# Scattering the expert results with an add onto cleared rows, one expert at a time

**Trace summary.** The page is one execution under the profiler, slowest core; times in us unless marked ns, Lnnn a source line. Parts: engine busy times, 40 slices in busy tenths (PEclk is TensorE's granted clock), DMA queues, the critical chain, the costliest instruction groups (busy, mean ns, idle before and its releaser), DMA issues.

```text
span 1093.2 us, 19671 instructions
## 1 busy us (share of the span) xinstructions
PE 1060.0 (97%) x8116; PEld 693.8 (63%) x8116; DVE 439.5 (40%) x1092; ACT 281.0 (26%) x610; POOL 130.7 (12%) x167
## 2 busy tenths in 40 slices
PE   8999999999999999999999999999999999997987
PEld 6899999999976766888754433444434444443323
DVE  5414433343158756888864421212211111111156
ACT  7212223211127863223121111111111111111114
POOL 1002210002100000000011121121111112021110
PEclk9999999999999999999999999999999999999999
DMA  7215482624133006112989999999999999999987
GB/s 257 75 40 169 133 280 65 230 58 136 59 107 108 3 28 245 67 78 105 408 352 403 401 421 420 419 419 421 419 419 420 419 418 420 419 417 420 420 321 289
DMA packets 78894, 292.65 MB, mean 268 GB/s; under 512 B 10610, under 2 KB 35338, under 8 KB 53906
## 3 DMA queue, kind: packets, MB, share of 16 engines
q1 hardware_dynamic: 62674, 247.09, 56.9%
q0 software_dynamic: 14960, 40.03, 10.3%
q10 hardware_dynamic: 1168, 4.23, 1.0%
HBM read 274.29 MB, written 32.07 MB: 280 GB/s over the span
## 4 chain that ended last, share of the span: by engine, by line
PE 79%; DMA 11%; SPq 5%; DVE 3%; ACT 1%; issue 1%; DVEq 0%; ACTq 0%
PE psum L1302 14%; PE psum L928 9%; PE psum L930 8%; DMA expert_w<-in_w_up 8%; PE psum L929 8%; PE psum L1360 6%; PE psum L1316 5%; SPq L787 5%; PE psum L1062 3%; PE psum L1064 3%; PE psum L1063 3%; PE psum L1343 2%; DMA y_tile<-y_rows 2%; PE psum L1013 2%; PE psum L1286 2%; PE psum L1029 1%
## 5 line engine op out<-in xcount | busy, mean ns | idle before, releaser
L1302 PE MATMUL psum<-expert_w,xT 128*64 128x512 f32 x512 | 228.4, 599 | 10.1 <-DMA expert_w<-in_w_up 9.9
L1304 PE MATMUL psum<-expert_w,xT 128*64 128x512 f32 x512 | 228.6, 599 | 0.0
L928 PE MATMUL psum<-h_hi,w_hi 128*128 128x344 f32 (+2 forms) x576 | 185.8, 323 | 3.1 <-DVE h_lo L1825 3.0
L930 PE MATMUL psum<-h_hi,w_lo 128*128 128x344 f32 (+2 forms) x576 | 184.0, 319 | 0.0
L929 PE MATMUL psum<-h_lo,w_hi 128*128 128x344 f32 (+2 forms) x576 | 183.9, 319 | 0.0
L1302 PEld LDWEIGHTS psum<-expert_w,xT 128*64 128x64 f32 x512 | 68.9, 138 | 145.9 <-issue 143.6
L1360 PE MATMUL psum<-expert_w,hT 128*64 128x512 f32 x512 | 116.9, 598 | 0.9 <-DVE hT L2421 0.9
L928 PEld LDWEIGHTS psum<-h_hi,w_hi 128*128 128x128 f32 x576 | 108.2, 188 | 5.6 <-DVE h_lo L1825 3.9
L930 PEld LDWEIGHTS psum<-h_hi,w_lo 128*128 128x128 f32 x576 | 108.3, 188 | 0.0
L929 PEld LDWEIGHTS psum<-h_lo,w_hi 128*128 128x128 f32 x576 | 108.2, 188 | 0.0
L2409 DVE TENSOR_TENSOR hid<-psum,silu_gate 64x512 f32<-64x512 f32 x32 | 21.9, 683 | 199.2 <-ACT silu_gate L1664 188.9
(11 more groups left out here) (337 smaller groups left out, 1400.0 us busy)
## 6 DMA issues: line engine op xcount, KB each, us to landing
expert_w<-in_w_gate SPq DMA_DIRECT2D x64, 1024.0 KB, 25.8
expert_w<-in_w_up SPq DMA_DIRECT2D x64, 1024.0 KB, 27.9
expert_w<-in_w_down SPq DMA_DIRECT2D x64, 1024.0 KB, 27.4
w_raw<-in_w_in SPq DMA_DIRECT2D x24, 512.0 KB, 4.0
y_tile<-y_rows SPq DMA_DIRECT2D x16, 512.0 KB, 13.9
kv<-in_cache_k POOLq DMA_DIRECT2D x24, 256.0 KB, 4.1
kv<-in_cache_v POOLq DMA_DIRECT2D x24, 256.0 KB, 4.7
x_tile<-in_x_prompt SPq DMA_DIRECT2D x8, 512.0 KB, 5.6
```

What stands on the lines that cost most here:

```text
L928: mm(ps, wh[:, k, :], h_hi[:, k, cols], start=(k == 0), stop=False)
L930: ins = mm(ps, wl[:, k, :], h_hi[:, k, cols], start=False, stop=(k == KD - 1))
L1302: mm(bank(0)[0:HEAD, :], xT[:, k, 0:HEAD], up[:, k, :], start=(k == 0), stop=(k == KD - 1), skip_group_check=True)
L1304: ins = mm(bank(0)[HEAD:P, :], xT[:, k, 0:HEAD], gate[:, k, :], start=(k == 0), stop=(k == KD - 1), skip_group_check=True)
```

**Timings so far.**

| what | value |
|---|---|
| median of 3 runs | 1094.42 us (1093.81 to 1095.13) |
| span of the profiled execution | 1093.2 us |
| TensorE busy | 1060.0 us (97%) |
| VectorE busy | 439.5 us (40%) |
| ScalarE busy | 281.0 us (26%) |
| GpSimd busy | 130.7 us (12%) |
| moved by DMA | 292.65 MB, mean 268 GB/s |
| of it on the software queue (GpSimd's) | 40.03 MB, 10.3% of the time of 16 engines |
| HBM read, written | 274.29 MB, 32.07 MB |

**Computes.**

```python
def _moe(x, w_rg, b_rg, w_re, b_re, w_gate, w_up, w_down):
    ...
    gates = jax.nn.softmax(top_v, axis=-1) * jnp.take_along_axis(p_group, g_sel[:, None], axis=1)
    e_flat = (g_sel[:, None] * EXPERTS_PER_GROUP + top_i).reshape(-1)
    ...
    def expert_block(args):
        xb, e = args
        hid = jax.nn.silu(xb @ w_gate[e]) * (xb @ w_up[e])
        return hid @ w_down[e]
    ybuf = lax.map(expert_block, (xbuf.reshape(n_blocks, MOE_BLOCK, D), block_e)).reshape(-1, D)
    out = jax.ops.segment_sum(gate_s[:, None] * ybuf[dest].astype(jnp.float32), tok_s, num_segments=T)
```

**Patch.**

`y_rows` grows by 1,032 + 128 spare rows, and all of its rows are cleared (25 stores of zeros in place of 9, three for each of nine weight tiles of the input projection). The index of an unused slot names a spare piece, one for each partition, in place of an index past the end. Head and tail scatters add to what lies in DRAM, and an expert's scatters are issued once those of the expert before have landed.

```diff
+YROWS = 3 * NTOK + P
+CLEARS = -(-YROWS // P)
...
-        tok, tok + NTOK, np.full((P, 1), EPS), p // HEAD, p // TAIL,
+        tok, tok + NTOK, np.full((P, 1), EPS), p // HEAD, p // TAIL, 2 * NTOK + 1 + (p + HEAD) % P,
+        2 * NTOK + 1 + p,
...
-        y_d = nc.dram_tensor("y_rows", [2 * NTOK, D], F32, kind="Internal").ap()
+        y_d = nc.dram_tensor("y_rows", [YROWS, D], F32, kind="Internal").ap()
...
-                if t == CLEAR_AT:
-                    for c in range(NT):
-                        sp.dma_start(y_d[P * c:P * c + rows(c), :], a["zeros"][0:rows(c), :]).then_inc(y_cleared, 16)
+                if CLEAR_AT <= t < CLEAR_AT + 9:
+                    for c in range(3 * (t - CLEAR_AT), min(3 * (t - CLEAR_AT) + 3, CLEARS)):
+                        n = min(P, YROWS - P * c)
+                        sp.dma_start(y_d[P * c:P * c + n, :], a["zeros"][0:n, :]).then_inc(y_cleared, 16)
...
-                vec.tensor_scalar(d_with_last, turned, 0.0, DROP, ALU.is_equal, ALU.mult)
+                for part, spare in enumerate((spare_half, spare_quarter)):
+                    vec.tensor_scalar(both(d_with_last)[:, part, :], both(turned)[:, part, :], 0.0, spare,
+                                      ALU.is_equal, ALU.mult)
...
             def send_head(idx, sent, y_head=y_head):
 
                 gp.indirect_dma_start(y_halves, bass.IndirectOffsetOnAxis(ap=idx, axis=0), y_head, None,
-                                      bounds_check=4 * NTOK - 1, oob_is_err=False).then_inc(sent, 16)
+                                      bounds_check=2 * YROWS - 1, oob_is_err=True,
+                                      compute_op=ALU.add).then_inc(sent, 16)
 
             def send_tail(idx, sent):
 
                 gp.indirect_dma_start(y_quarters, bass.IndirectOffsetOnAxis(ap=idx, axis=0), y_tail, None,
-                                      bounds_check=8 * NTOK - 1, oob_is_err=False).then_inc(sent, 16)
+                                      bounds_check=4 * YROWS - 1, oob_is_err=True,
+                                      compute_op=ALU.add).then_inc(sent, 16)
...
-                    pool.wait_ge(y_cleared, 16 * NT)
+                    pool.wait_ge(y_cleared, 16 * CLEARS)
                     pool.wait_ge(sorted_in, 2)
...
                     n = b - 2
+                    if n >= 1:
+                        if n < NE - 1:
+                            pool.wait_ge(first.sent, 16 * n)
+                        else:
+                            pool.wait_ge(second_last_sent, 16)
+                        pool.wait_ge(first.tail_sent, 16 * tails[n])
                     if heavy[n]:
                         pool.wait_ge(first.tail_out, 2 * tails[n] + 2)
                         send_tail(column_of_block(n, sidx_t, smid_t), first.tail_sent)
```

More of the change, by code:

```diff
@@ L140, in program @@
         keep = Pack(0, XRES)
-        cst = keep("cst", [4 * P + 2 * NT + 3])
+        cst = keep("cst", [4 * P + 2 * NT + 5])
         gout = keep("gout", [KD])
@@ L163, in program @@
         eps = cst[:, 4 * P + 2 * NT:4 * P + 2 * NT + 1]
-        half_of, quarter_of = (cst[:, 4 * P + 2 * NT + i:4 * P + 2 * NT + i + 1] for i in (1, 2))
+        half_of, quarter_of, spare_half, spare_quarter = (
+            cst[:, 4 * P + 2 * NT + i:4 * P + 2 * NT + i + 1] for i in (1, 2, 3, 4))
         ssq_x, std_x, rst_x = stat[:, 0:9], stat[:, 9:18], stat[:, 18:27]
@@ L2164, in rows_of, with dests_of @@
                 follow(vec.tensor_tensor(row, row, drop, ALU.add))
-            def dests_of(tab, dest, drop, follow):
-                follow(vec.tensor_scalar(drop, tab, 0.0, DROP, ALU.is_equal, ALU.mult))
+            def dests_of(tab, dest, drop, spare, follow):
+                follow(vec.tensor_scalar(drop, tab, 0.0, spare, ALU.is_equal, ALU.mult))
                 follow(vec.scalar_tensor_tensor(out=dest, in0=tab, scalar=-1.0, in1=drop, op0=ALU.add, op1=ALU.add))
@@ L2397, in table_further @@
                 over_step(vec.tensor_copy(gidx[:, FIRST:NCOL], o_tab[:, 0, :]))
-                for part, (pieces, piece, idx) in enumerate(((2, half_of, sidx), (4, quarter_of, sidx_t))):
-                    dests_of(bank(5 + part)[:, 0:OVER], o_tab[:, 1, :], o_tab2, over_step)
+                for part, (pieces, piece, spare, idx) in enumerate(((2, half_of, spare_half, sidx), (4, quarter_of, spare_quarter, sidx_t))):
+                    dests_of(bank(5 + part)[:, 0:OVER], o_tab[:, 1, :], o_tab2, spare, over_step)
                     over_step(piece_of(o_tab[:, 0, :], o_tab[:, 1, :], pieces, piece))
```

**Effect.** The kernel now needs 2.9% more time.

The changed kernel takes 1126.37 us (median of 4 runs, 1124.33 to 1127.67) against 1094.12 us for the kernel before in the same comparison: ratio 1.0293, 95% interval 1.0278 to 1.0309. It is slower by 32 us; 1122 us, between 1099 and 1148, was predicted. The profiled execution's span is 1122.4 us, 29.2 us longer than before; it belongs to the fastest of the four runs (1124.33 us).

What follows compares the result with a forecast made beforehand. The prediction took the full DMA engines to bound the kernel while weights stream. To 1094.4 us it added 6 for spare rows, 20 for the adding reads and 2 for the end wait: 1122 us, between 1099 and 1148.

Steps and rivals of the forecast that it cites:

- The DMA engines are the limit: From about 560 us to the last weight at 1024 us: full DMA engines bound the kernel; added load delays weights almost one for one.
- The spare pieces cost 6 us: Head and tail scatters: unused slots now travel to spare rows, 2.4 MB more, 6 us at 419 GB/s.
- Reading the destination costs up to 26 us, of which 20 arrive: Scatters: each reads the row it adds to, 10.9 MB, 26 us at the price of other bytes; 20 us counted.
- loads that lie ahead in the ring: Weight stage: a few us of loads already ahead in the ring, the reason for counting 20 us of the reads' 26.
- Waiting for the previous expert's scatters costs little inside the stage, 2 us at the end: Expert loop: heads land in 7.2 us, experts take about 15; at the end the last scatter waits, adding 2 us.
- the clears cost nothing: Near 150 us: 16 further clears fall where TensorE is busy and DMA is not; none counted.
- adding costs nothing extra and the ring absorbs the spare rows: Weight stage: strongest way to not slower, about 1095 us; chance 0.04 for faster, 0.06 for within 0.2%.
- landings beyond 14 us stall every expert: Expert loop: upward risk that scatters landing later than 14 us would stall each expert; no size or separate chance given.

**Why the prediction came out right, and where its terms were off.**

The main cause, as the runs show it: the 16 DMA engines are full while the 32 experts' weights stream (a share of 1.01 to 1.03), and an adding scatter takes far more of their time than a plain one. The add accounts for 22.1 us with unused slots dropped (1117.45 against 1095.38 us) and 25.6 us with the spare rows (1126.37 against 1100.76 us), out of 32.

- **The DMA engines are the limit, so what is added delays the weights almost one for one.** Right as a mechanism. The last weights that TensorE waits for let it go on 27.6 us later, and with a quarter of the weight columns left out in both kernels from the fourth expert on, the change added 42 us of engine time and cost 2.4 us. "Almost one for one" was a little too much: 0.76 to 0.79 us came through per us of engine time. The Trainium skill, page "DMA: Bandwidth & Descriptors", section "Issuing engines are not separate DMA queues", says that DMAs run on the same 16 engines and interleave whichever engine started them. The trace agrees: from 700 to 1000 us SyncE's weights fell from 92.1% to 87.1% of the engines while GpSimd's queue rose from 9.0% to 15.6%.
- **The spare pieces cost 6 us.** 5.4 us when written plainly (1100.76 against 1095.38 us). Beside the add they cost 8.9 us (1126.37 against 1117.45 us), because then they are added too: 13.2 us of engine time in place of 7.0 us.
- **Reading the destination costs up to 26 us, of which 20 arrive.** The term was too small: 25.6 us arrived. Its price had been set at that of any other byte, 2.4 us per MB; the add took 34 us of engine time for 10.9 MB with spare rows and 27.8 us for 8.45 MB without, 3.1 to 3.3 us per MB on top of the plain write. The fraction that arrived was as forecast (25.6 of 34 us, against 20 of 26 us), but by luck, as its reason was wrong: loads that lie ahead in the ring would have to hold back the same few us each time. In the runs 1.6, 5.7 and 10.0 us did not arrive of 7.0, 27.8 and 41.0 us. The changed kernel's trace shows part of this: from 560 us to the last weights the shares of all queues add up to 102.6% in place of 101.3%, which is some 6 us of engine time that made the stage no longer. Why the shares add up to more is not shown. The Trainium skill, page "DMA: Bandwidth & Descriptors", section "Rules for kernel authors", says that an accumulating DMA reads its destination and writes it later. The added engine time would fit such a read, but no run here shows it: the queue's bytes (40.03 MB plain, 40.04 MB adding) don't contain it.
- **Waiting for the previous expert's scatters costs little inside the stage, 2 us at the end; the clears cost nothing.** The waits and the clears alone made 1.5 us (1095.38 us), with an interval that includes zero, and taking the waits away, with the add kept and unused slots dropped, changed 0.8 us. So the part inside the stage was right. At the end the last scatter did go later after the second-last (8.8 us against 6.3), but the chain runs through the reload of the first choice and TensorE's mixing, whose steps lie 29.2 to 29.4 us later throughout. No delay was added there, so the 2 us of the sum had no place on the chain. The clears were 17 more than before and not 16, and went from 143 to 243 us.
- **A term that was missing: 1.7 us of TensorE's clock.** TensorE's waits for weights rose from 9.9 to 28.0 us, and it was busy 1068.3 us in place of 1060.0 us for the same 8,116 matmuls. Of these 8.3 us, 1.7 us lie on the end of the chain, where matmuls ran at the lower clock after a wait of 2.94 us (8.9 us in place of 7.2 at a granted 0.81). Whether any of the rest reached the end, no run shows.
- **The two rivals.** That adding costs nothing extra and the ring absorbs the spare rows (1095 us) fell by the 25.6 and 5.4 us above. That landings beyond 14 us stall every expert fell too: a tail scatter landed 9.7 us after issue, and where GpSimd had to wait for the previous expert's head scatter before it could issue a tail (five times, 2.3 us at most), it issued the tail no later than 12.3 us after that head.

Of the sum, 6, 20 and 2 us were forecast for the spare pieces, the add and the waits; 5.4, 25.6 and 1.5 us were measured, the last not told from nothing. The total was 4 us short, and the add is the term that was too small.

**What to carry to other kernels.**

Where a profile shows the DMA share at 1.0 through a stage, price a change to any queue by engine time, not by bytes or by GpSimd's issue time: the queue's share times the span, in two runs, gives it directly. Here 0.76 to 0.79 us of each us of engine time reached the end. An adding scatter costs engine time even when it moves no more counted bytes (here 3.1 to 3.3 us per MB on top of the write), so keep plain writes wherever each row has one writer, and drop unused slots rather than send them to spare rows. Whether the same change is nearly free elsewhere depends on the room the engines have: with a quarter of the weight columns left out, and TensorE the limit, it cost 2.4 us.

**What the runs showed of the hardware beyond expectation.**

- The add raised the software queue's packets from 14,960 to 18,832 and its engine time by 28 to 34 us, but left its bytes unchanged (40.03 and 40.04 MB, or 42.45 MB in both with the spare pieces). The profile's HBM counts (283.26 MB read, 41.05 MB written) are the same in all of these, even where 2.4 MB more is scattered, so they can't tell what the add reads. The byte counts of the profile don't price the add; the shares do.
- Issuing an indirect scatter of 128 pieces took GpSimd 1.55 us with the add and 0.98 us without.
- Dropping unused slots or writing them made no difference to the packet count (14,960 both, plain), only to the bytes (2.4 MB) and the engine time (7 us).
- Why the add costs 3.1 to 3.3 us per MB, and whether it goes by the byte or by the piece, stays open: no run varied the size of a piece.
